# Attention of one head group and sequence behind whole tiles of the next one's projection, values projected weights-stationary, q, k and v kept by stream

## The edit

The projection is cut into seven phases: group 0 prompt, group 0 sample, group 1 prompt, and so on, and the channels last. A phase is a list of tiles (128 weight columns by 512 tokens, 24 matmuls) for q, k and v of one group and sequence; a prompt phase has twelve, a sample phase six. Behind the last matmul of a tile come some steps of the attention of the phase before (a step is scores with an earlier unit's outputs, or transposes); steps_after deals them out by weights. Values are projected weights-stationary into vT, feature by token, and turned into V by TensorE transposes, two value tiles to a bank, between the tiles of k (or k and q). q, k and v are evicted with their residue classes (streams) contiguous, so the attention reads them with unit stride. For room, sc and orow go from three buffers to two, pT from two to one, outputs goes to bank 4, which the transposes of the next unit use too, and the weights of q are loaded a second time for the sample (15 weight blocks instead of 12). The old forms of bank_free, project, tokens_first and channels, and the old loops of each engine, go.

```diff
-        qT = at("qT", 128, [P, 2, TOKENS])
-        kT = at("kT", 140, [P, 2, TOKENS])
-        V = at("V", 152, [P, MAXV, GW])
-        band = at("band", 168, [P, 2 * HEADS, 2 * P])
-        same = at("same", 176, [P, 2, HEADS, P])
-        sc = at("sc", 180, [P, 3, HEADS, 2 * P])
-        pT = at("pT", 192, [P, 2, HEADS, 2, P])
-        orow = at("orow", 200, [P, 3, AROW])
+        qT = [at("qTP", 128, [P, 2, SEQS[0][1]]), at("qTS", 164, [P, 2, SEQS[1][1]])]
+        kT = [at("kTP", 136, [P, 2, SEQS[0][1]]), at("kTS", 168, [P, 2, SEQS[1][1]])]
+        V = [at("VP", 144, [P, MAXV[0], GW]), at("VS", 172, [P, MAXV[1], GW])]
+        vT = at("vT", 156, [P, 2, SEQS[0][1]])
+        band = at("band", 177, [P, 2 * HEADS, 2 * P])
+        same = at("same", 185, [P, 2, HEADS, P])
+        sc = at("sc", 189, [P, 2, HEADS, 2 * P])
+        pT = at("pT", 197, [P, HEADS, 2, P])
+        orow = at("orow", 201, [P, 2, AROW])
         rowstat = at("rowstat", 203.125, [P, 4, 2 * HEADS])
...
-            return (n % 3) * ATT_W + (n // 3) * WB if n < 9 else 3 * ATT_W + (n - 9) * WB
+            return (0, 2, 1, 0)[n % 4] * ATT_W + (n // 4) * WB if n < 12 else 3 * ATT_W + (n - 12) * WB
...
+        o_st = sems("o_st", 2)
...
+        Piece = namedtuple("Piece", "kind block hp c values")
+        QUARTERS = 4
+        def pieces_of(ph):
+            if ph == 2 * NG:
+                return [Piece("u", 4 * NG + m, 0, t, ()) for m in range(3) for t in range(NT)]
+            g, s = divmod(ph, 2)
+            chunks = SEQS[s][1] // CH
+            tiles = lambda kind, block: [Piece(kind, block, hp, c, ()) for hp in range(2) for c in range(chunks)]
+            nv = len(VALUES[g][s])
+            turns = [Piece("V", None, 0, 0, tuple(range(v, min(v + 2, nv)))) for v in range(0, nv, 2)]
+            if s == 0:
+                first, rest = tiles("q", 4 * g) + tiles("v", 4 * g + 1), tiles("k", 4 * g + 2)
+            else:
+                first, rest = tiles("v", 4 * g + 1), tiles("k", 4 * g + 2) + tiles("q", 4 * g + 3)
+            out = list(first)
+            for i, piece in enumerate(rest):
+                out.append(piece)
+                out += turns[i * len(turns) // len(rest):(i + 1) * len(turns) // len(rest)]
+            return out
+        PHASES = [pieces_of(ph) for ph in range(2 * NG + 1)]
+        PB = [sum(len(x) for x in PHASES[:ph]) for ph in range(len(PHASES) + 1)]
+        flat = [piece for x in PHASES for piece in x]
+        LAST = [max(p for p, piece in enumerate(flat) if piece.block == n) for n in range(4 * NG + 3)]
...
+        units = [(g, t) for g in range(NG) for s in range(2) for t in PLANS[g][0] if t.s == s]
+        NU = len(units)
+        first_unit = [next(n for n, (g, t) in enumerate(units) if (g, t.s) == divmod(ph, 2)) for ph in range(2 * NG)] + [NU]
...
+        def steps_after(ph, at_piece, quarter):
+            if ph == 0:
+                return range(0)
+            weight = [[1] if piece.kind == "V" else [0] * (QUARTERS - 1) + [12 if piece.kind != "u" else 8] for piece in PHASES[ph]]
+            total = sum(sum(x) for x in weight) if ph < 2 * NG else sum(sum(x) for x in weight[:2 * NT])
+            steps = 2 * (first_unit[ph] - first_unit[ph - 1]) + 3
+            before = sum(sum(x) for x in weight[:at_piece]) + sum(weight[at_piece][:quarter])
+            upto = lambda done: min(steps, steps * done // total)
+            return range(upto(before), upto(before + weight[at_piece][quarter]))
+        def slots(ph):
+            for i, piece in enumerate(PHASES[ph]):
+                last = 0 if piece.kind == "V" else QUARTERS - 1
+                for quarter in range(last + 1):
+                    yield PB[ph] + i, piece, quarter, quarter == last, steps_after(ph, i, quarter)
+        def split_after(p):
+            return [n for n in range(2, 4 * NG + 3) if p == next(i for i in range(LAST[n - 2] + 1, len(flat)) if flat[i].kind != "V")]
...
+        def by_stream(buf, p, piece, ph):
+            g, s = divmod(ph, 2)
+            r, a = streams(g, s), CH // streams(g, s)
+            return buf[:, piece.hp, 0:SEQS[s][1]].rearrange("p (r n) -> p r n", r=r)[:, :, piece.c * a:(piece.c + 1) * a], \
+                ps[:, 6 + p % 2, :].rearrange("p (n r) -> p r n", r=r)
...
+                for ph in range(len(PHASES)):
+                    for p, piece, quarter, last, steps in slots(ph):
+                        if last and piece.block is not None and p == LAST[piece.block] and piece.block + 2 < len(LAST):
+                            sp.wait_ge(p_mm, p + 1)
+                            load_in_block(sp, piece.block + 2)
+                        for step in steps:
+                            n = first_unit[ph - 1] + step // 2
+                            if step % 2 == 0 and first_unit[ph - 1] <= n - 2:
+                                store(n - 2)
+                for b in range(2):
+                    sp.wait_ge(o_st[b], 16 * (NU // 2))
...
+                def bank_free(p):
+                    if p >= 2 and flat[p - 2].kind in "qvu":
+                        pe.wait_ge(ev_act, BY_ACT[p - 2])
+                    elif p >= 2:
+                        pe.wait_ge(ev_dve, BY_DVE[p - 2])
+                def project(p, piece, s, quarter):
+                    n = piece.block
+                    if quarter == 0:
+                        pe.wait_ge(b_cut, n + 1)
+                        bank_free(p)
+                    bank, base = ps[:, 6 + p % 2, :], SEQS[s][0] + piece.c * CH
+                    for k in range(quarter * KT // QUARTERS, (quarter + 1) * KT // QUARTERS):
+                        high, low = (w[:, n % 2, k, piece.hp * P:(piece.hp + 1) * P] for w in (whigh, wlow))
+                        pe.matmul(bank, high, xhigh[:, k, base:base + CH], start=k == 0, stop=False)
+                        pe.matmul(bank, high, xlow[:, k, base:base + CH], start=False, stop=False)
+                        mm = pe.matmul(bank, low, xhigh[:, k, base:base + CH], start=False, stop=k == KT - 1)
+                    if quarter == QUARTERS - 1:
+                        mm.then_inc(p_mm, 1)
...
+                def turn_values(p, piece, ph):
+                    g, s = divmod(ph, 2)
+                    last_v = max(i for i in range(PB[ph], PB[ph + 1]) if flat[i].kind == "v")
+                    pe.wait_ge(ev_act, BY_ACT[last_v])
+                    bank_free(p)
+                    for i, v in enumerate(piece.values):
+                        _, r, _, a = VALUES[g][s][v]
+                        first = r * stream_length(g, s) + a
+                        for hp in range(2):
+                            mm = pe.transpose(ps[:, 6 + p % 2, (2 * i + hp) * P:(2 * i + hp + 1) * P], vT[:, hp, first:first + P], ident[:, :])
                     mm.then_inc(p_mm, 1)
...
                 def scores(n):
-                    g, i, t = units[n]
+                    g, t = units[n]
                     if n >= 2:
                         pe.wait_ge(s_max, 4 * (n - 1))
-                    w = sum(w for _, w, _ in t.keys)
+                    w = key_columns(t)
+                    first = t.r * stream_length(g, t.s)
                     for h in range(HEADS):
                         rows = slice(64 * (h % 2), 64 * (h % 2) + 64)
-                        mm = pe.matmul(bank_rows(2 * (n % 2) + h % 2, h, w),
-                                       of_class(qT[rows, h // 2, :], t.s, g, t.r, t.classes, t.q0, P),
-                                       of_class(kT[rows, h // 2, :], t.s, g, t.r, t.classes, t.k0, w),
-                                       start=True, stop=True)
+                        mm = pe.matmul(bank_rows(2 * (n % 2) + h % 2, h, w), qT[t.s][rows, h // 2, first + t.q0:first + t.q0 + P],
+                                       kT[t.s][rows, h // 2, first + t.k0:first + t.k0 + w], start=True, stop=True)
...
                 def turn(n):
-                    g, i, t = units[n]
+                    g, t = units[n]
                     pe.wait_ge(s_exp, 4 * (n + 1))
                     if n:
-                        pe.wait_ge(pt_evA, n)
-                        pe.wait_ge(pt_evD, n)
+                        pe.wait_ge(o_ev, n)
                     for h in range(HEADS):
...
                 def outputs(n):
-                    g, i, t = units[n]
+                    g, t = units[n]
                     pe.wait_ge(pt_evA, n + 1)
                     pe.wait_ge(pt_evD, n + 1)
-                    if n >= 2:
-                        pe.wait_ge(o_ev, n - 1)
+                    before = len(VALUES[g][0]) if t.s else 0
                     for h in range(HEADS):
                         for c, (v, w, p0) in enumerate(t.keys):
-                            mm = pe.matmul(ps[:, 6 + n % 2, h * HD:(h + 1) * HD], pT[p0:p0 + w, n % 2, h, c, :],
-                                           V[p0:p0 + w, v, h * HD:(h + 1) * HD], start=c == 0, stop=c == len(t.keys) - 1)
```

(202 more changed lines are left out.)

45 lines of the change are left out of this document (4 added, 41 removed).

## What the kernel has to compute

```python
xn = rmsnorm(x, norm1_g[l])
proj = xn @ w_in[l]                    # 1024 x (3 * 768 + 768): q, k, v and u
q = proj[..., :ATT_W].reshape(B, S, N_GROUPS, HEADS_PER_GROUP, HEAD_DIM)   # 3 groups, 4 heads of 64
k, v = ...                             # likewise
u = proj[..., 3 * ATT_W:]              # channels of the Fourier mixing
for g, (win, dil) in enumerate(((128, 1), (512, 4), (2048, 16))):
    # each query i attends to i + dil * j, |j| <= win / 2 / dil = 64, inside its residue class
    s = einsum(q / sqrt(64), k window) + rel_bias[bucket]; s = where(mask, s, NEG)
    m = max(s); p = exp(s - m); den = sum(p)
    o = einsum(p, v window) / den;  lse = m + log(den)
# groups merged by their denominators; then Fourier mixing, gates, w_out, and a 16-expert
# expert-choice SwiGLU, which takes most of the time
```

## Baseline

| | us |
|---|---|
| time, median of 3 runs (lowest to highest) | 3421.0 (3420.97 to 3424.55) |
| the profiled execution: its own time, its span | 3423.16, 3421.0 |
| TensorE busy / weight loads / VectorE / ScalarE | 3234.2 / 2862.2 / 1859.1 / 1425.7 |
| mean granted clock of TensorE | 0.955 |
| all idle of TensorE from 60 to 760 us put down to a named wait, longest group (on the exponentials) | 6.3 |

### Profiler output for the unedited kernel

How to read it: one execution, slowest core, us unless ns; L and a number is a source line. 1 busy time by engine, 2 the same in 40 slices (tenths; PEclk the granted TensorE clock), 3 DMA queues, 4 the chain that set the end, 5 groups by cost and what they waited for, 6 DMA issues and landing times. The chain is left out here.

```text
span 3421.0 us, 45950 instructions
## 1 busy us (share of the span) xinstructions
PE 3234.2 (95%) x17752; PEld 2862.2 (84%) x17752; DVE 1859.1 (54%) x2794; ACT 1425.7 (42%) x1969; POOL 118.8 (3%) x133
## 2 busy tenths in 40 slices
PE   6999999999999999958999999999999999999993
PEld 4879889898778785538999999999999999999993
DVE  4141211306443432396677777776777777776773
ACT  4030120312332321215555555555555555555552
POOL 0000000000000000000000000000000000000000
PEclk9999879699999999978999999999999999999997
DMA  4000000003223334216767776777677767776664
GB/s 164 25 32 25 18 27 13 32 13 105 72 86 98 101 120 166 93 43 216 240 221 243 238 239 223 253 239 231 219 254 239 239 216 244 240 238 225 235 230 163
DMA packets 456896, 540.51 MB, mean 158 GB/s; under 512 B 13131, under 2 KB 373323, under 8 KB 456684
## 3 DMA queue, kind: packets, MB, share of 16 engines
q1 hardware_dynamic: 449644, 514.18, 44.2%
q0 software_dynamic: 7168, 25.17, 3.3%
HBM read 499.83 MB, written 39.47 MB: 158 GB/s over the span
## 5 line engine op out<-in xcount | busy, mean ns | idle before, releaser
L1441 PE MATMUL ps<-xsplit,wh 128*128 128x384 f32 x4096 | 1169.1, 360 | 2.2 <-DVE xsplit L1536 2.2
L1443 PE MATMUL ps<-xsplit,wl 128*128 128x192 f32 x4096 | 1028.0, 251 | 0.0
L1529 DVE TENSOR_TENSOR wl<-raw,wh 128x2048 fp32r<-128x2048 f32 x384 | 876.6, 2283 | 116.6 <-ACT wh L1486 115.4
L1486 ACT ACTIVATE wh<-raw 128x2048 fp32r<-128x2048 f32 x384 | 734.0, 1912 | 349.3 <-PE ps L1465 323.5
L1443 PEld LDWEIGHTS ps<-xsplit,wl 128*128 128x128 f32 x4096 | 785.8, 192 | 0.6
L1441 PEld LDWEIGHTS ps<-xsplit,wh 128*128 128x128 f32 x4096 | 770.0, 188 | 3.0 <-issue 2.4
L1500 ACT ACTIVATE low<-ps 128x384 f32<-128x384 f32 x256 | 125.7, 491 | 435.7 <-PE ps L1443 435.7
L1545 DVE TENSOR_TENSOR gu<-ps,low 128x384 f32<-128x384 f32 x256 | 142.8, 558 | 221.4 <-ACT low L1500 221.4
L1058 DVE TENSOR_TENSOR glow<-graw,ghigh 128x1024 fp32r<-128x1024 f32 x72 | 88.1, 1225 | 236.7 <-ACT ghigh L1014 236.7
L549 PE MATMUL ps<-whigh,xhigh 128*128 128x256 f32 x624 | 204.2, 327 | 3.6 <-ACT u L683 3.0
L550 PE MATMUL ps<-wlow,xhigh 128*128 128x256 f32 x624 | 204.1, 327 | 0.0
(11 more groups left out here) (207 smaller groups left out, 4551.0 us busy)
## 6 DMA issues: line engine op xcount, KB each, us to landing
raw<-in_w_exp_gate_dram SPq DMA_DIRECT2D x128, 1024.0 KB, 5.2
raw<-in_w_exp_up_dram SPq DMA_DIRECT2D x128, 1024.0 KB, 7.5
raw<-in_w_exp_down_dram SPq DMA_DIRECT2D x128, 1024.0 KB, 6.0
graw<-in_w_gate_dram SPq DMA_DIRECT2D x96, 256.0 KB, 2.9
wraw<-in_w_in_dram SPq DMA_DIRECT2D x12, 1024.0 KB, 5.0
graw<-in_w_four_br_dram SPq DMA_DIRECT2D x24, 384.0 KB, 3.5
xin<-in_x_dram SPq DMA_DIRECT2D x12, 512.0 KB, 3.7
xres<-in_x_dram SPq DMA_DIRECT2D x12, 512.0 KB, 3.5
```

The source lines that it names most:

```text
L1441: pe.matmul(ps[:, bank, 0:2 * CAP], wh[:, q % AHEAD, tile], xsplit[:, k, :, :].rearrange("p s t -> p (s t)"), start=k == 0, stop=False)
L1443: mm = pe.matmul(ps[:, bank, CAP:2 * CAP], wl[:, q % AHEAD, tile], xsplit[:, k, 0, :], start=False, stop=k == KT - 1)
L1486: act.activation(cut_part(wh, q), raw_part(q), ACT.Copy).then_inc(w_high, 1)
L1529: dve.tensor_tensor(cut_part(wl, q), raw_part(q), cut_part(wh, q).bitcast(F32), ALU.subtract).then_inc(w_cut, 1)
```

## A guess before measuring

The prediction took TensorE to bound the projection and attention stage. The values' projection would save 89 us and attention 31, together 120 less, giving 3301 us, range 3255 to 3350.

## Measured

Faster: a run takes 2.7% less time than it did.

The changed kernel takes 3327.8 us (median of 4 runs, 3325.5 to 3332.5) where the kernel before takes 3421.4: the ratio is 0.9726, with a 95% interval of 0.9709 to 0.9743, or 93.7 us less. The profiled execution has a span of 3330.4 us, 90.6 less than before. The first matmul of the projection starts at 70.6 us (before at 69.2), and the last one for the channels ends near 684 us and not near 772: the stage is 89.5 us shorter, so nearly the whole gain lies in it.

What follows compares the result with a forecast made beforehand.

Steps and rivals of the forecast that it cites:

- the projection of the values: Projection stage on TensorE: values weights-stationary, with their transposes, take 106 us where they took 195, so 89 us go.
- The turns: TensorE transposes that turn the projected values: 84 of them, about 9 us by the transposes of attention.
- the size of what overlap leaves: Attention behind projection tiles: costs 179 us instead of 210, so 31 go.
- 18 batches: Three phases with eight units behind six tiles: TensorE waits in one batch in two, 3.5 us each, 63 us.
- whole tiles should hold the clock: Projection tiles between attention steps: they should hold TensorE's clock and hide latency, but only between batches; no separate size.
- its work at full clock: Attention on TensorE: twenty units of about 3.8 us and sixteen of half the size, some 106 us in 210.
- The extra weight blocks: Three more weight blocks in the changed kernel: 10 us more, counted in attention's 179.
- The way to a slower end: Batches hold the clock at half for 18 tiles, 97 us more; late weight blocks, 40; 3438 us, slower 0.04.

## Review

### Why the forecast held, and where it was too large

**The main cause is the projection of the values.** Done alone, with attention left as it was, it made the kernel 79.9 us faster (3341.5 us), of 93.7 for the whole change. The step of the forecast that put it at 89 us was right in its mechanism: with 128 tokens stationary that lie 4 or 8 apart (the forecast said 4 or 16; but group 2 packs two or four of its 16 classes into a tile), a matmul of 256 columns took 0.23 us and not 0.12 as with neighbouring tokens, about as long as one of 512 columns with weights stationary. By group the trace of that run shows it: 41.1 us became 39 in group 0, where tokens lie side by side, 90.2 became 40 in group 1, and 69.2 became 36 in group 2, the turning included: 85 us. The turns were the term of this sum that was mis-sized: the forecast put 84 transposes at 9 us by those of attention (at 1.07 us for eight, that would be 11), and they took 17. Attention behind them took 197.5 us where it took 189.6 before; whether that is more than the swing of its clock from one execution to the next is not shown. The channels, tokens-stationary with a stride of 2, start 169 matmuls in 20 us, as the values of group 0 with a stride of 1 do. The Trainium skill ("SBUF — State Buffer", the section on Door 1, its note on cachelines) says that lines of 16 bytes want two hits each, and gives 4 fp32 as the free stride. The two hits agree with 0.12 us at strides 1 and 2; the figure of 4 does not, since a stride of 4 takes 0.23, and the measurement decides.

**The step that failed is the size of what overlap leaves.** The forecast had attention at 210 us before (what was left of the stage) and 179 after, 31 less. Counted in the traces as attention's own stretches, what the projection's tiles take above 5.44 us each (24 matmuls at the full clock) and what the channels take longer at their start, it cost some 202 us before (189.6, 6.5 and 6) and 199 after (174.1 and 25.1): 3 us less. The miss of 27 us (3301 forecast, 3327.8 measured) lies nearly all here; the forecast held because the values carry the gain and its range reached nearly 50 us to either side. The forecast priced 18 batches at 3.5 us of waiting, with the full clock in between. The waits themselves were below that (34.0 us for evicted transposes and outputs), but "whole tiles should hold the clock" did not hold: in the three phases with eight units behind six tiles it was granted 0.80 to 0.86. In one batch it fell to 0.50 in a wait of 2.5 us; behind a second one of 2.1 us the outputs took 3.68 us and not 1.89, and the next tile started its matmuls 0.43 us apart for some 3.3 us before it was back at 0.23. The Trainium skill ("TensorE: Matmul & The Clock Gate", Part 1) says that the clock has these two levels and that activity releases it; the trace agrees with 0.43 and 0.23 us for the same matmul.

**That the batches are the cause was shown by dealing out the same steps differently.** Behind every quarter of a tile they made the kernel 48 us faster than the change (3279.5 us), with a clock of 0.95 to 1.00 in those phases and waits of 8.8 us; attention's own stretches came to 116 us, near the 106 that the forecast gave for its work at full clock. All behind the first tile they made it 137 us slower (3465.2 us), at a clock of 0.50 from 180 to 220 us. What in a batch brings the clock down stays open: dealing the steps out takes away the waits and puts dense matmuls between the small ones at once, and in the kernel before the clock was 0.59 in attention alone, from 440 to 460 us, while TensorE shows 20.00 of 20 us busy. So the overlap does hide much, but most of what it hides is what the new attention costs by itself: standing alone it is 127 us slower than the old one with the same projection and streams (3337.8 us). Which of its parts costs that was not taken apart: one buffer of pT and not two, two of sc and not three, outputs in the bank of the transposes, transposes directly ahead of outputs, and the extra weight blocks come together. Against that kernel the whole-tile overlap is worth 10 us net, and 3 by the count above. Attention alone swings by more than that (189.6, 197.5 and 207.3 us in the traces of three kernels that run it alone), so this small gain is not settled.

**The extra weight blocks** were priced at 10 us. TensorE waits for no weights, but the split of a block stands ahead of the steps on ScalarE and VectorE, 1.9 and 2.3 us that hold up an eviction. With the splits put behind the steps, the kernel was some 8 us faster (3319.8 us, an interval that just touches the change's). That moves the splits of 13 blocks, so the price of the three extra ones is not shown.

**Keeping q and k by stream** was given no price and is worth none that can be told: added to the projection of the values alone, it gave 3.7 us (3337.8), inside a spread of 23.

**The way to a slower end** that the forecast named, the clock held at half through all 18 tiles of those phases and weight blocks that come late, was seen in part: the clock fell in batches, but was back within a tile where the timeline shows it, and TensorE waited for no weights.

### What to carry to other kernels

Price overlap by the longest chain inside one slot of the interleaving, not by the sum of the work: steps that depend on each other and stand back to back wait as if alone, and what is lost in clock is paid by their own matmuls and by the first dense ones behind them. Deal dependent steps out one at a time. Try helper work of the evicting engines (weight splits) behind the steps that TensorE waits for; here that was worth some 8 us, with intervals that touch. Where a stationary operand is read with a stride, compare start-to-start times by stride before choosing which operand stands still.

### What the runs showed of the hardware

- A strided stationary operand of four-byte elements costs time that the moving columns don't hide: matmuls of 256 columns start 0.12 us apart at token strides 1 and 2, and 0.23 to 0.24 in group 1 (a stride of 4) and group 2 (8 and 4) in the kernel before. The weight loads fill 20.00 of 20 us in either case, and 16.6 where 512 columns move.
- Strided eviction from PSUM cost nothing: 128 x 512 with streams sorted out took 598 ns on ScalarE and 692 on VectorE, what the contiguous copies took before.
- The clock fell on attention's small fp32 matmuls with waits of only 2 to 3 us among them: in the kernel with all steps in one batch it stood at 0.50, the level of 1.2 GHz, from 180 to 220 us. It was low without waits too: 0.59 from 440 to 460 us in the kernel before, with TensorE busy throughout. Between dense matmuls, one step behind every six, it stayed at 0.95 to 1.00.
